# A norm's weight moved into the split weights and its row scale into a Gelu, with the normalised input rebuilt beside the products

## The chip, the cores and the metric

One Trainium2 chip, one of its cores. The metric is the device time of one execution in microseconds (us). The kernel before took 967.4 us, the median of three runs (967.22 to 969.13). Everything is float32; products that must be exact to nearly full float32 are made of three products in the fast fp32r format, from a high part and a low part of each factor.

## The reference

The first steps, which the change touches, and what follows in words:

```python
def rms_norm(x, g):
    xf = x.astype(jnp.float32)
    y = xf * lax.rsqrt(jnp.mean(xf * xf, axis=-1, keepdims=True) + EPS)
    return (y * g.astype(jnp.float32)).astype(x.dtype)

h = rms_norm(x, norm_mix_pre[l])          # x: 512 tokens x 1024 channels
z = h @ w_in                              # 1024 x 10240, split in ten
...
y_s = spatial_gating(jax.nn.gelu(s_u), jax.nn.gelu(s_v), ...)
```

The columns `s_v` of the product are what the kernel makes first; they pass a Gelu and a LayerNorm over channels. The other nine parts of the product feed a gated convolution, a depthwise convolution of 31 taps with LayerNorm, and the spatial gating; three branch products, gates, an output product, a second norm and a squared-ReLU MLP follow.

## The kernel before, in words

Tokens stand in four chunks of 128 (`CH` = 4), channels in eight tiles of 128 (`KT` = 8). Weights come in units of 128 x 1024, streamed by SyncE through two buffers `raw` (L444). ScalarE makes the high part `w_hi` of a unit (`split_hi`, L661, recorded at L659), VectorE the low part `w_lo` = raw - w_hi (`split_lo`, L1027, recorded at L1023); both go into a ring of four (`RING`). A buffer of `raw` is loaded again once the low part of its unit is done. TensorE makes each product as high x high, high x low and low x high (`products`, L1537; L1539, L1541, L1543).

The first stage makes `s_v` by token. Units 0 to 3 hold its first 512 columns, each unit two of the eight channel tiles; units 4 to 7 hold the second 512. For each chunk of x: ScalarE squares and sums (`sum_squares`, L686), GpSimd adds the epsilon and takes the reciprocal root (`inverse_rms`, L552), VectorE multiplies x by the row scale and by the norm's weight, which is loaded as a row spread over all partitions (L1054), TensorE turns the result in eight 128 x 128 pieces into two banks of `ps` (`turn`, L1576), ScalarE and VectorE split the turned halves into `a_hi` and `a_lo` (`turned_hi`, L690; `turned_lo`, L1042). `V_BLOCKS` (L49) is the order by hand of the 16 blocks (chunk, unit) for the first four units, and `V_TURNS` (L51) says behind which block the next chunk is turned. `WARM` and `WARM_AGAIN` are counts of products of ones ahead of and behind the first turns (L1613). Then `token_unit` (L1569) makes units 4 to 7, 24 products each.

After unit 3 and after unit 7 ScalarE passes four banks through the Gelu into `by_token` (L720), and VectorE takes LayerNorm statistics (L1072). Each engine runs its own list in the order written, and waits at semaphores. `a_hi` and `a_lo` are read again by all the units of the next stage, the mixing loop from L1634 on, and by the gates: they are the normalised x, turned, in two parts.

Of the kernel before, what the change touches and what calls it, by code (L numbers as in the profile page):

```python
# [46 lines left out]

WARM, WARM_AGAIN = 20, 6
V_BLOCKS = ((0, 0), (0, 1), (0, 2), (1, 0), (1, 1), (1, 2), (0, 3), (1, 3), (2, 0), (2, 1), (2, 2), (2, 3),  # L49
            (3, 0), (3, 1), (3, 2), (3, 3))  # L50
V_TURNS = {(0, 1): 1, (1, 2): 2, (2, 1): 3}  # L51

# [184 lines left out]

def build(nc, x_d, units_d, cols_d, rows_d, ws_d, bs_d, out_d):
    kept_d = nc.dram_tensor("mixed_kept", (SEQ, D), F32, kind="Internal").ap()
    with ExitStack() as ctx:  # L240
# [64 lines left out]
        ps = ctx.enter_context(nc.psum_tensor("ps", [P, 8, 512], F32))  # L305

        raw_v = over("raw_v", [P, 2, D], "v_tile")
        raw_d = over("raw_d", [P, 2, D], "conf", 2 * D)
# [40 lines left out]
        x_again = sem("x_again")  # L349
        rows_loaded = sem("rows_loaded")  # L350
        rows_again = sem("rows_again")
# [90 lines left out]
        def _(sp):  # L442
# [11 lines left out]
            x_load(1)  # L454
            for slot in range(RAW):
                sp.wait_ge(w_lo_ready, slot + 1)
                load(RAW + slot, slot)
                x_load(2 + slot)
            sp.dma_start(cols[:, :, :], cols_d).then_inc(cols_loaded, 16)
# [197 lines left out]
        def _(act):  # L657
# [31 lines left out]

            def turned_hi(n, c, dst, banks):  # L690

                for g in range(2):
                    act.wait_ge(turned, 2 * n + g + 1)
                    copy_hi(dst[:, 4 * g:4 * g + 4, c * P:(c + 1) * P],
                            ps[:, banks + g, :].rearrange("p (k t) -> p k t", k=4)
                            ).then_inc(act_hi_ready, 1)


            for c in range(CH):
                act.wait_ge(x_loaded[c], 16)  # L700
                sum_squares(c, resid[:, c, :].rearrange("p (b n) -> p b n", b=2),
                            ps[:, 2 * c:2 * c + 2, :])
                if c == 0:
                    split_hi(Count(0))
                elif c < CH - 1:
                    split_hi(Count(c + 1))
                    turned_hi(c, c, a_hi, 2 * c)
                if c == 0:
                    turned_hi(0, 0, a_hi, 0)
                    split_hi(Count(1))  # L710
            turned_hi(CH - 1, CH - 1, a_hi, 2 * (CH - 1))


            for n in range(2 * CH):
                u = Count(U_V + n)
                after(u)
                if n % CH == CH - 1:
# [133 lines left out]
            def x_turned(c):  # L851

                for g in range(2):
                    act.wait_ge(turned, 2 * (CH + c) + g + 1)
# [165 lines left out]
        def _(dve):  # L1020
# [20 lines left out]

            def turned_lo(n, c, hi, dst, banks):  # L1042
                for g in range(2):
                    dve.wait_ge(act_hi_ready, 2 * n + g + 1)
                    lo(dst[:, 4 * g:4 * g + 4, c * P:(c + 1) * P],
                       ps[:, banks + g, :].rearrange("p (k t) -> p k t", k=4),
                       hi[:, 4 * g:4 * g + 4, c * P:(c + 1) * P]).then_inc(act_lo_ready, 1)


            dve.wait_ge(rows_loaded, 16)  # L1050
            for c in range(CH):
                dve.wait_ge(x_loaded[c], 16)
                dve.wait_ge(rstd_ready, c + 1)
                nc.vector.scalar_tensor_tensor(out=by_token[:, c, :], in0=resid[:, c, :],  # L1054
                                               scalar=rstd[:, c:c + 1], in1=row[0], op0=ALU.mult,
                                               op1=ALU.mult).then_inc(normed, 1)
                if c < CH - 1:
                    split_lo(Count(c + 1 if c else 0))
                turned_lo(c, c, a_hi, a_lo, 2 * c)
                if c == 0:  # L1060
                    split_lo(Count(1))

# [334 lines left out]
            for q in range(QUARTERS):  # L1397
# [86 lines left out]
                if q == 0:  # L1484
                    dve.wait_ge(turned, 4 * CH)
                for n, product in enumerate(ORDER[DOWN]):
# [49 lines left out]
        def _(pe):  # L1536
# [49 lines left out]
            def resident_products(first_unit, hi, low, second_hi, second_lo, before_piece, between):  # L1586


                for n, piece in BLOCK_PIECES:
# [13 lines left out]
                    between(n, piece)  # L1603

            def s_v_block(c, n):

                u = Count(U_V + n)
                return token_block(c, n, a_hi, a_lo, w_hi[:, u.ring, :], w_lo[:, u.ring, :], c)

# [8 lines left out]
            pe.wait_ge(consts_ready, 5)  # L1618
            turn(0, 0, 0)
            keep_warm(WARM_AGAIN)  # L1620
            for c, n in V_BLOCKS:
# [5 lines left out]
                if (c, n) in V_TURNS:  # L1627
                    turn(V_TURNS[c, n], V_TURNS[c, n], 2 * V_TURNS[c, n])
# [50 lines left out]
            def turn_between(n, piece):  # L1679
                for c in range(CH - 1):  # L1680
                    if (n, piece) == (BLOCKS.index((c, 1)) + 2, 1):
                        turn(CH + c, c, 2 * c)

# [63 lines left out]
            for q in range(QUARTERS):  # L1747
                for product in ORDER[UP]:
                    for h in range(2):
                        if q == 0 and h == 0:  # L1750
                            pe.wait_ge(x_lo_ready, X_DONE[SET_OF[product]])
                        up_bank_free(q, product, h)
                        up_unit(q, product, h, (lambda: turn(2 * CH - 1, CH - 1, 2 * (CH - 1)))
                                if (q, product, h) == (0, 2, 0) else None)
# [64 lines left out]
```

## Time and profile before

| What | Value |
|---|---|
| median of three runs | 967.4 us |
| the profiled execution | 965.76 us |
| its span | 964.0 us |
| TensorE busy | 953.5 us, 99% |
| VectorE busy | 725.4 us, 75% |
| ScalarE busy | 423.1 us, 44% |
| GpSimd busy | 104.5 us, 11% |
| first product of real weights | at 10.82 us |
| first product of unit 4 | at 36.84 us |
| first product of the mixing loop | at 58.60 us |

Times of rows count from the span's start; the execution's own time is 1.76 us longer than its span. Successive products of 128 x 512 begin 0.227 us apart while each is listed with some 0.39 us, since they are pipelined; so spacing is read from start times. The rest of the page speaks of stages that the change does not touch.

### The profile page before, as it was taken

What the parts mean: (1) busy time and instruction counts of PE and PEld (TensorE: products, weight loads), DVE (VectorE), ACT (ScalarE), POOL (GpSimd) and SP (SyncE); (2) the same over time, 40 slices, a digit from 0 to 9 for tenths busy, and PEclk for the clock granted to TensorE, in tenths of its full rate; (3) what the DMA queues carried; (4) which work ended last, traced back from release to release, by engine and by line L of the source; (5) the groups of instructions that cost most, each with busy time, mean ns of one, the idle gap of its engine ahead of it and who ended that gap; (6) DMA issues with size and microseconds to landing.
All of it is one profiled execution on the core that took longest, in us unless ns stands there. A gap on an engine that the chain in (4) does not pass through costs nothing.

```text
span 964.0 us, 13489 instructions
## 1 busy us (share of the span) xinstructions
PE 953.5 (99%) x4878; PEld 814.0 (84%) x4878; DVE 725.4 (75%) x841; ACT 423.1 (44%) x523; POOL 104.5 (11%) x128
## 2 busy tenths in 40 slices
PE   9999999999999999999999999999999999999996
PEld 7888888888888888888888888899889979989985
DVE  5458888889888888886585444589986886796698
ACT  5433332333233222223365332467735745754674
POOL 1100000001000001113200000131102111111110
PEclk9999999999999999999999999999999999999998
DMA  6323322232332222224235333558999688788964
GB/s 246 96 90 121 104 92 93 91 110 92 95 106 87 88 87 88 87 88 132 90 101 202 109 109 109 196 156 197 281 263 228 186 218 225 173 205 245 258 185 130
DMA packets 39484, 141.28 MB, mean 147 GB/s; under 512 B 4496, under 2 KB 4624, under 8 KB 39440
## 3 DMA queue, kind: packets, MB, share of 16 engines
q1 hardware_dynamic: 30912, 110.27, 33.1%
q0 software_dynamic: 7712, 27.27, 15.4%
q10 hardware_dynamic: 816, 3.15, 0.9%
q8 instruction: 28, 0.46, 0.2%
q14 instruction: 16, 0.13, 0.0%
HBM read 136.47 MB, written 4.19 MB: 146 GB/s over the span
## 4 chain that ended last, share of the span: by engine, by line
PE 96%; DMA 1%; DVE 1%; ACT 1%; issue 1%; POOL 0%; DVEq 0%; ACTq 0%; POOLq 0%
PE ps L1539 26%; PE ps L1543 26%; PE ps L1541 26%; PE ps L1702 6%; PE ps L1704 6%; PE ps L1706 6%; DMA raw_d<-units_in 1%; PE ps L1613 1%; PE ps L1643 1%; PE ps L1582 1%; ACT w_hi L659 0%; DVE w_lo L1023 0%; ACT h_hi L659 0%; PE ps L1641 0%; DVE wide L1391 0%
## 5 line engine op out<-in xcount | busy, mean ns | idle before, releaser
L1539 PE MATMUL ps<-a_hi,w_hi 128*128 128x512 f32 x576 | 225.7, 392 | 0.0
L1541 PE MATMUL ps<-a_lo,w_hi 128*128 128x512 f32 x576 | 224.2, 389 | 0.0
L1543 PE MATMUL ps<-a_hi,w_lo 128*128 128x512 f32 x576 | 224.1, 389 | 0.0
L1023 DVE TENSOR_TENSOR w_lo<-raw,w_hi 128x1024 fp32r<-128x1024 f32 x124 | 153.1, 1237 | 91.4 <-ACT w_hi L659 90.9
L659 ACT ACTIVATE w_hi<-raw 128x1024 fp32r<-128x1024 f32 x124 | 130.2, 1056 | 189.2 <-PE ps L1543 116.8
L1099 DVE SCALAR_TENSOR_TENSOR conf<-glu,cols,conf (+1 forms) x240 | 186.7, 778 | 27.5 <-DVE conf L1099 26.4
L1543 PEld LDWEIGHTS ps<-a_hi,w_lo 128*128 128x128 f32 x576 | 108.2, 188 | 22.7
L1539 PEld LDWEIGHTS ps<-a_hi,w_hi 128*128 128x128 f32 x576 | 108.1, 188 | 22.6 <-issue 0.5
L1541 PEld LDWEIGHTS ps<-a_lo,w_hi 128*128 128x128 f32 x576 | 108.1, 188 | 22.5 <-issue 0.5
L1023 DVE TENSOR_TENSOR w_lo<-glu,w_hi 128x1024 fp32r<-128x1024 f32 x56 | 67.5, 1220 | 34.9 <-ACT w_hi L659 34.8
L1539 PE MATMUL ps<-w_hi,h_hi 128*128 128x512 f32 x224 | 87.9, 392 | 0.7 <-DVE wide L1374 0.6
L1543 PE MATMUL ps<-w_hi,h_lo 128*128 128x512 f32 x224 | 87.3, 390 | 0.0
L1541 PE MATMUL ps<-w_lo,h_hi 128*128 128x512 f32 x224 | 87.3, 390 | 0.0
L659 ACT ACTIVATE w_hi<-glu 128x1024 fp32r<-128x1024 f32 x56 | 58.1, 1052 | 46.9 <-PE ps L1543 20.4
L1702 PE MATMUL ps<-x_plain_hi,w_hi 128*128 128x256 f32 x256 | 72.9, 285 | 0.1
L1704 PE MATMUL ps<-x_plain_lo,w_hi 128*128 128x256 f32 x256 | 72.4, 283 | 0.0
L1706 PE MATMUL ps<-x_plain_hi,w_lo 128*128 128x256 f32 x256 | 72.4, 283 | 0.0
L1702 PE MATMUL ps<-x_diff_hi,w_hi 128*128 128x256 f32 x192 | 54.5, 284 | 0.0
L1706 PE MATMUL ps<-x_diff_hi,w_lo 128*128 128x256 f32 x192 | 54.3, 283 | 0.0
L1704 PE MATMUL ps<-x_diff_lo,w_hi 128*128 128x256 f32 x192 | 54.3, 283 | 0.0
L1539 PEld LDWEIGHTS ps<-w_hi,h_hi 128*128 128x128 f32 x224 | 42.0, 188 | 12.1 <-DVE w_lo L1023 3.0
L1539 PE MATMUL ps<-b_hi,w_hi 128*128 128x512 f32 x128 | 49.9, 390 | 0.0
(171 smaller groups left out, 1609.9 us busy)
## 6 DMA issues: line engine op xcount, KB each, us to landing
raw<-units_in SPq DMA_DIRECT2D x142, 512.0 KB, 3.3
glu<-units_in SPq DMA_DIRECT2D x26, 512.0 KB, 6.8
glu<-units_in POOLq DMA_DIRECT2D x26, 512.0 KB, 8.3
raw_d<-units_in POOLq DMA_DIRECT2D x24, 512.0 KB, 6.6
raw_v<-units_in SPq DMA_DIRECT2D x16, 512.0 KB, 7.5
raw_d<-units_in SPq DMA_DIRECT2D x8, 512.0 KB, 6.3
conf<-x_in SPq DMA_DIRECT2D x4, 512.0 KB, 4.8
conf<-x_in ACTq DMA_DIRECT2D x1, 2048.0 KB, 7.9
```

Source lines behind the costliest of these rows:

```text
L659: return nc.scalar.activation(dst, src, ACT.Copy, scale=scale)
L1023: return nc.vector.tensor_tensor(dst, src, hi, ALU.subtract)
L1099: nc.vector.scalar_tensor_tensor(out=conf[:, tile, :], in0=glu[:, tile, k:k + SEQ], scalar=cols[:, tile, COL_CONF + k:COL_CONF + k + 1], i ...
L1539: nc.tensor.matmul(ps[:, bank, :], left_hi, right_hi, start=first, stop=False, skip_group_check=on_top)
L1541: nc.tensor.matmul(ps[:, bank, :], left_hi, right_lo, start=False, stop=False, skip_group_check=on_top)
L1543: return nc.tensor.matmul(ps[:, bank, :], left_lo, right_hi, start=False, stop=final, skip_group_check=on_top)
L1582: mm = nc.tensor.transpose(ps[:, banks + g, k * P:(k + 1) * P], by_token[:, c, at:at + P], ident[:, :])
L1613: nc.tensor.matmul(ps[:, 7, :], ones[:, :], ones[:, :].unsqueeze(1).to_broadcast([P, CH, P]), start=True, stop=True)
L1643: mm = nc.tensor.matmul(ps[:, 6, c * P:(c + 1) * P], v_tile[:, c, :], ws_raw[:, b, :], start=True, stop=True)
L1702: nc.tensor.matmul(out, w_hi[:, u % RING, w], hi[:, k, :], start=not free and k == 0, stop=False, skip_group_check=free)
L1704: nc.tensor.matmul(out, w_hi[:, u % RING, w], low[:, k, :], start=False, stop=False, skip_group_check=free)
L1706: mm = nc.tensor.matmul(out, w_lo[:, u % RING, w], hi[:, k, :], start=False, stop=k == CH - 1, skip_group_check=free)
```

## The change

x is turned as it is loaded, unscaled (`turn_x`), and its turned parts go into `c_hi` and `c_lo`. The norm's weight is a column for each channel tile (`norm_cols`, a new input of 128 x 8 that lies in `bias`) and is multiplied into the eight units of the first stage while they are split (`scaled_hi`, `scaled_lo`, each in two halves, as a unit holds two channel tiles). The row scale is put into the Gelu's `scale`. The squares are taken later, in place over x.

What the later stages read, `a_hi` and `a_lo`, is made during the second half of the first stage. Four diagonal 128 x 128 matrices of the row scales are put into `y_s`; a full-precision product with ones spreads them over all partitions, behind block (3, 1) (`V_SCALES`); ScalarE copies the result into `u_act`. In four blocks of two tiles, VectorE adds `c_hi` and `c_lo` and multiplies by weight and scale into `plain_x` (over `glu`), ScalarE makes `a_hi` and VectorE `a_lo`. `A_BLOCKS` says after which unit's step each block follows. TensorE waits for all four ahead of the mixing loop.

```diff
-WARM, WARM_AGAIN = 20, 6
+WARM, WARM_AGAIN = 6, 11
-V_TURNS = {(0, 1): 1, (1, 2): 2, (2, 1): 3}
+V_TURNS = {(0, 0): 1, (1, 1): 2, (2, 1): 3}
+V_SCALES = (3, 1)
+A_BLOCKS = {3: (0,), 4: (1,), 5: (2, 3)}
...
             x_load(0)
-            sp.dma_start(row[0], rows_d[ROW_MIX_PRE:ROW_MIX_PRE + 1, :].to_broadcast([P, D])
-                         ).then_inc(rows_loaded, 16)
-            for slot in range(RAW):
+            sp.dma_start(norm_cols, norm_d).then_inc(norm_loaded, 16)
+            load(0, 0)
+            load(1, 1)
+            x_load(1)
...
+            def scaled_hi(n):
+                u = Count(U_V + n)
+                act.wait_ge(raw_loaded[u.raw], u.loads())
+                for b in range(2):
+                    k = 2 * (n % CH) + b
+                    mm = copy_hi(w_hi[:, u.ring, b * HALF:(b + 1) * HALF],
+                                 raw[:, u.raw, b * HALF:(b + 1) * HALF], norm_cols[:, k:k + 1])
+                mm.then_inc(w_hi_ready, 1)
...
+            act.wait_ge(scales_spread, 1)
+            nc.scalar.activation(u_act[:, :], ps[:, CH, :], ACT.Copy).then_inc(scales_kept, 1)
+
+            def a_hi_block(m):
+                at = slice(2 * m, 2 * m + 2)
+                act.wait_ge(x_scaled, m + 1)
+                copy_hi(a_hi[:, at, :], plain_x[:, at, :]).then_inc(a_hi_ready, 1)
...
-                                             ps[:, half * CH + c, :],
-                                             ACT.Gelu_apprx_tanh).then_inc(v_ready, 1)
-                split_hi(u.plus(RING))
+                                             ps[:, half * CH + c, :], ACT.Gelu_apprx_tanh,
+                                             scale=rstd[:, c:c + 1]).then_inc(v_ready, 1)
+                if n < CH:
+                    scaled_hi(CH + n)
+                else:
+                    split_hi(u.plus(RING))
+                for m in A_BLOCKS.get(n, ()):
+                    a_hi_block(m)
...
+            def scaled_block(m):
+                for k in range(2 * m, 2 * m + 2):
+                    nc.vector.tensor_tensor(plain_x[:, k, :], c_hi[:, k, :], c_lo[:, k, :],
+                                            ALU.add).then_inc(x_summed, 1)
+                    dve.wait_ge(x_summed, k + 1)
+                    mm = nc.vector.scalar_tensor_tensor(out=plain_x[:, k, :], in0=plain_x[:, k, :],
+                                                        scalar=norm_cols[:, k:k + 1], in1=u_act[:, :],
+                                                        op0=ALU.mult, op1=ALU.mult)
+                mm.then_inc(x_scaled, 1)
+
+            def a_lo_block(m):
+                at = slice(2 * m, 2 * m + 2)
+                dve.wait_ge(a_hi_ready, m + 1)
+                lo(a_lo[:, at, :], plain_x[:, at, :], a_hi[:, at, :]).then_inc(a_lo_ready, 1)
...
-                split_lo(u.plus(RING))
+                if n < CH:
+                    scaled_lo(CH + n)
+                else:
+                    split_lo(u.plus(RING))
+                if n == CH - 1:
+                    dve.wait_ge(act_lo_ready, 2 * CH)
+                    dve.wait_ge(scales_kept, 1)
+                for m in A_BLOCKS.get(n - 1, ()):
+                    a_lo_block(m)
+                for m in A_BLOCKS.get(n, ()):
+                    scaled_block(m)
...
+                if (c, n) == V_SCALES:
+                    pe.wait_ge(scales_ready, CH)
+                    nc.tensor.matmul(ps[:, CH, :], ones[:, :].bitcast(F32), y_s[:, :], start=True,
+                                     stop=True).then_inc(scales_spread, 1)
+            pe.wait_ge(scales_kept, 1)
             for n in range(CH, 2 * CH):
-                token_unit(Count(U_V + n), n % CH, n // CH, a_hi, a_lo)
+                token_unit(Count(U_V + n), n % CH, n // CH, c_hi, c_lo)
+            pe.wait_ge(a_lo_ready, KT // 2)
```

The rows below are instructions in an engine's order, with the line, the operation, what it writes and reads, and the semaphores that it waits for.

TensorE at its start, before: warming products of ones, the first eight turns of the normalised chunk (`wide`), warming products, and the first product of unit 0.

```order
L1613 MATMUL ps<-ones 128x512 [waits consts_ready]
L1613 MATMUL ps<-ones 128x512 x19
L1582 MATMUL ps<-ident,wide 128x128 [waits normed,consts_ready]
L1582 MATMUL ps<-ident,wide 128x128 x7
L1613 MATMUL ps<-ones 128x512 x6
L1539 MATMUL ps<-w_hi,a_hi 128x512 [waits w_lo_ready,act_lo_ready]
```

TensorE at the same place, now; `conf` is where x is loaded.

```order
L1704 MATMUL ps<-ones 128x512 [waits consts_ready]
L1704 MATMUL ps<-ones 128x512 x5
L1692 MATMUL ps<-ident,conf 128x128 [waits x_loaded0,consts_ready]
L1692 MATMUL ps<-ident,conf 128x128 x7
L1704 MATMUL ps<-ones 128x512 x11
L1621 MATMUL ps<-w_hi,c_hi 128x512 [waits w_lo_ready,act_lo_ready]
```

The turns wait for x itself, 6 products stand ahead of them where 20 stood, and 11 behind them where 6 stood.

VectorE in the second half of the first stage, before: the low parts of units 4 to 8, statistics, the low parts of units 9 to 11, statistics.

```order
L1065 TENSOR_SCALAR cols<-cols 128x8x31 [waits cols_loaded]
L1023 TENSOR_TENSOR w_lo<-raw,w_hi 128x1024 [waits w_hi_ready,unit_done] x5
L1072 BN_STATS bn<-wide 128x6 [waits v_ready] x4
L1023 TENSOR_TENSOR w_lo<-raw,w_hi 128x1024 [waits w_hi_ready,unit_done] x3
L1072 BN_STATS bn<-wide 128x6 [waits v_ready] x4
```

VectorE at the same place, now, from the last half of unit 7's low part to unit 9's; `glu` is where the plain x is built, tile by tile.

```order
L1068 SCALAR_TENSOR_TENSOR w_lo<-raw,bias,w_hi 128x512
L1122 TENSOR_TENSOR glu<-c_hi,c_lo 128x512 [waits scales_kept,act_lo_ready]
L1125 SCALAR_TENSOR_TENSOR glu<-glu,bias,u_act 128x512 [waits x_summed]
L1122 TENSOR_TENSOR glu<-c_hi,c_lo 128x512
L1125 SCALAR_TENSOR_TENSOR glu<-glu,bias,u_act 128x512 [waits x_summed]
L1067 TENSOR_TENSOR w_lo<-raw,w_hi 128x1024 [waits w_hi_ready,unit_done]
L1067 TENSOR_TENSOR a_lo<-glu,a_hi 128x1024 [waits a_hi_ready]
```

A second block of four such rows stands ahead of the statistics, and two blocks ahead of unit 10's low part; before, nothing stood there.

ScalarE at the same place, before: unit 6, the table and the Gelus, units 7 to 10.

```order
L659 ACTIVATE w_hi<-raw 128x1024 [waits unit_done,raw_loaded0]
L720 ACT_TABLE_LOAD
L720 ACTIVATE wide<-ps 128x512 [waits unit_done]
L720 ACTIVATE wide<-ps 128x512 x3
L659 ACTIVATE w_hi<-raw 128x1024 [waits unit_done,raw_loaded1]
```

ScalarE at the same place, now, from the table load to unit 10.

```order
L759 ACT_TABLE_LOAD [waits rstd_ready]
L759 ACTIVATE wide<-ps,rstd 128x512 [waits unit_done]
L759 ACTIVATE wide<-ps,rstd 128x512 x3
L674 ACTIVATE w_hi<-raw,bias 128x512 [waits raw_loaded1]
L674 ACTIVATE w_hi<-raw,bias 128x512
L674 ACTIVATE a_hi<-glu 128x1024 [waits x_scaled]
L674 ACTIVATE w_hi<-raw 128x1024 [waits unit_done,raw_loaded0]
L674 ACTIVATE a_hi<-glu 128x1024 [waits x_scaled]
L674 ACTIVATE w_hi<-raw 128x1024 [waits unit_done,raw_loaded1]
L674 ACTIVATE a_hi<-glu 128x1024 [waits x_scaled] x2
L674 ACTIVATE w_hi<-raw 128x1024 [waits unit_done,raw_loaded0]
```

The high parts of x stand between the high parts of units 7, 8, 9 and 10, and each waits for VectorE's tiles.

## Rows read from the trace of the kernel before

**Rows 1.** The page, part 1: busy time of each engine, its share of the span.

```profile
PE 953.5 (99%) x4878; PEld 814.0 (84%) x4878; DVE 725.4 (75%) x841; ACT 423.1 (44%) x523; POOL 104.5 (11%) x128
```

**Rows 2.** Waits of TensorE behind the first constant, to 60 us: total, times, longest.

```profile
PE ps L1582 <- DVE wide L1054: 0.4, 1, 0.4
PE ps L1539 <- DVE w_lo L1023: 0.3, 2, 0.2
```

**Rows 3.** Windows: length; busy PE, PEld, DVE, ACT, POOL (instructions); clock, DMA share, GB/s.

```profile
0.00:10.82 10.82, 9.42 (x34) 7.30 (x34) 3.16 (x4) 5.30 (x7) 1.78 (x11) 1.00 0.69 242
10.82:36.84 26.02, 25.26 (x121) 20.49 (x121) 14.34 (x16) 10.71 (x17) 4.93 (x10) 1.00 0.43 141
36.84:58.60 21.76, 21.76 (x98) 18.02 (x96) 8.51 (x9) 8.53 (x10) 0.00 (x0) 1.00 0.49 165
```

**Rows 4.** Timeline of the start: start us, length, engine, line, operation.

```profile
1.38 7.16 PE L1613 MATMUL ps<-ones 128*128 128x512 f32 x20 [1.38 <-POOL ones L544]
4.23 1.03 ACT L687 ACTIVATE ps<-conf 128x1024 f32<-128x1024 f32 x1 [2.14 <-DMA conf<-x_in]
6.47 1.29 DVE L1054 SCALAR_TENSOR_TENSOR wide<-conf,rstd,glu 128x1024 f32<-128x1024 f32 x1 [6.47 <-DMA glu<-rows_in]
7.86 1.06 ACT L659 ACTIVATE w_hi<-raw 128x1024 fp32r<-128x1024 f32 x1 [2.48 <-DMA raw<-units_in]
10.82 0.50 PE L1539 MATMUL ps<-w_hi,a_hi 128*128 128x512 f32 x1
```

**Rows 5.** Line L1613, from 3 to 4 and 7 to 8.3 us: ns min/median/max, starts.

```profile
L1613 PE MATMUL ps<-ones x4: 628/628/628, 2.4 to 3.7; 128*128 128x512 f32 x4
L1613 PE MATMUL ps<-ones x7: 387/395/398, 6.8 to 8.1; 128*128 128x512 f32 x7
```

**Rows 6.** Timeline of TensorE around eight turns, and at a full-precision product.

```profile
27.56 0.39 PE L1543 MATMUL ps<-w_hi,a_lo 128*128 128x512 f32 x1
...
28.58 0.48 PE L1539 MATMUL ps<-w_hi,a_hi 128*128 128x512 f32 x1
...
437.41 0.39 PE L1543 MATMUL ps<-c_hi,w_lo 128*128 128x512 f32 x1
437.64 1.02 PE L1663 MATMUL ps<-u_act,mean_of 128*128 128x512 f32 x2
438.72 0.39 PE L1541 MATMUL ps<-a_lo,w_hi 128*128 128x512 f32 x1
```

**Rows 7.** Timeline of TensorE at unit 4's and the mixing loop's first product.

```profile
36.84 0.39 PE L1539 MATMUL ps<-w_hi,a_hi 128*128 128x512 f32 x1
...
58.60 0.39 PE L1539 MATMUL ps<-a_hi,w_hi 128*128 128x512 f32 x1
```

**Rows 8.** Durations by shape, first 80 us; the last two from their own lines.

```profile
L1054 DVE SCALAR_TENSOR_TENSOR wide<-conf,rstd,glu 128x1024 f32<-128x1024 f32 x4 | 5.1, 1284 | 9.8 <-DMA glu<-rows_in 6.5 <-POOL rstd L562 3.4
L756 ACT ACTIVATE y_a<-prod,cols x8: 725/726/729, 82.1 to 318.6; 128x512 f32<-128x512 f32 x8
L1023 DVE TENSOR_TENSOR b_lo<-y_a,b_hi x1: 684/684/684, 91.7 to 91.7; 128x512 fp32r<-128x512 f32 x1
```

**Rows 9.** Timelines of SyncE, ScalarE and VectorE, 35 to 45 us.

```profile
35.60 6.13 SPq L444 DMA_DIRECT2D raw<-units_in  x3
38.84 1.06 ACT L659 ACTIVATE w_hi<-raw 128x1024 fp32r<-128x1024 f32 x1 [3.38 <-DMA raw<-units_in]
41.22 2.07 ACT L720 ACTIVATE wide<-ps 128x512 f32<-128x512 f32 x4
43.14 1.08 ACT L659 ACTIVATE w_hi<-raw 128x1024 fp32r<-128x1024 f32 x1
40.01 1.22 DVE L1023 TENSOR_TENSOR w_lo<-raw,w_hi 128x1024 fp32r<-128x1024 f32 x1 [3.22 <-ACT w_hi L659]
```

**Rows 10.** Timeline of VectorE: four statistics, and three dependent scalings.

```profile
46.95 2.47 DVE L1072 BATCH_NORM_STATS2 bn<-wide 128x6 f32<-128x512 f32 x4
105.77 2.32 DVE L1099 SCALAR_TENSOR_TENSOR conf<-glu,cols,conf 128x512 f32<-128x512 f32 x3
```

More of the change, by code:

```diff
@@ L349, in build @@
         x_again = sem("x_again")
-        rows_loaded = sem("rows_loaded")
+        norm_loaded = sem("norm_loaded")
+        x_turned_ready = sem("x_turned_ready")
+        scales_ready = sem("scales_ready")
+        scales_spread = sem("scales_spread")
+        scales_kept = sem("scales_kept")
+        x_summed = sem("x_summed")
+        x_scaled = sem("x_scaled")
+        a_hi_ready = sem("a_hi_ready")
+        a_lo_ready = sem("a_lo_ready")
         rows_again = sem("rows_again")
@@ L449, in _ @@
             x_load(0)
-            sp.dma_start(row[0], rows_d[ROW_MIX_PRE:ROW_MIX_PRE + 1, :].to_broadcast([P, D])
-                         ).then_inc(rows_loaded, 16)
-            for slot in range(RAW):
+            sp.dma_start(norm_cols, norm_d).then_inc(norm_loaded, 16)
+            load(0, 0)
+            load(1, 1)
+            x_load(1)
+            for slot in range(2, RAW):
                 load(slot, slot)
-            x_load(1)
+            x_load(2)
             for slot in range(RAW):
@@ new lines, in squares @@
+            def squares(c):
+                act.wait_ge(x_loaded[c], 16)
+                act.wait_ge(x_turned_ready, 2 * (c + 1))
+                sum_squares(c, resid[:, c, :], resid[:, c, :])
+            turned_hi(0, 0)
+            act.wait_ge(norm_loaded, 16)
+            scaled_hi(0)
+            scaled_hi(1)
+            turned_hi(0, 1)
+            for g in range(2):
+                turned_hi(1, g)
+            scaled_hi(2)
+            squares(0)
+            for g in range(2):
+                turned_hi(2, g)
@@ new lines, in _ @@
+            scaled_hi(3)
+            squares(1)
+            squares(2)
+            for g in range(2):
+                turned_hi(3, g)
+            squares(3)
+            act.wait_ge(scales_spread, 1)
[4 more added lines that the diff above has]
+                copy_hi(a_hi[:, at, :], plain_x[:, at, :]).then_inc(a_hi_ready, 1)
@@ L853, in x_turned @@
                 for g in range(2):
[L854 removed]
+                    act.wait_ge(turned, 2 * c + g + 1)
                     src = ps[:, 2 * c + g, :].rearrange("p (k t) -> p k t", k=CH)
@@ new lines, in scaled_lo @@
+            def scaled_lo(n):
+                u = Count(U_V + n)
+                dve.wait_ge(w_hi_ready, u.times(1, 1))
+                for b in range(2):
+                    k = 2 * (n % CH) + b
+                    half = slice(b * HALF, (b + 1) * HALF)
+                    mm = lo(w_lo[:, u.ring, half], raw[:, u.raw, half], w_hi[:, u.ring, half],
+                            norm_cols[:, k:k + 1])
+                mm.then_inc(w_lo_ready, 1)
+            turned_lo(0, 0)
+            dve.wait_ge(norm_loaded, 16)
@@ L1051, in _ @@
+            scaled_lo(0)
+            scaled_lo(1)
+            turned_lo(0, 1)
+            for c in range(1, CH):
+                for g in range(2):
+                    turned_lo(c, g)
+                if c < CH - 1:
+                    scaled_lo(c + 1)
+            dve.wait_ge(consts_ready, 5)
             for c in range(CH):
-                dve.wait_ge(x_loaded[c], 16)
                 dve.wait_ge(rstd_ready, c + 1)
-                nc.vector.scalar_tensor_tensor(out=by_token[:, c, :], in0=resid[:, c, :],
-                                               scalar=rstd[:, c:c + 1], in1=row[0], op0=ALU.mult,
-                                               op1=ALU.mult).then_inc(normed, 1)
@@ L1057, in _ @@
[L1057 to L1061, printed above, removed]
+                nc.vector.tensor_scalar(y_s[:, c * P:(c + 1) * P], ident[:, :], rstd[:, c:c + 1], None,
+                                        ALU.mult).then_inc(scales_ready, 1)
+            def scaled_block(m):
[7 more added lines that the diff above has]
+                mm.then_inc(x_scaled, 1)
@@ L1484, in _ @@
                 if q == 0:
-                    dve.wait_ge(turned, 4 * CH)
+                    dve.wait_ge(turned, 2 * CH)
                 for n, product in enumerate(ORDER[DOWN]):
@@ L1603, in resident_products, with turn_x @@
                     between(n, piece)
+            def turn_x(c):
+                pe.wait_ge(x_loaded[c], 16)
+                for g in range(2):
+                    for k in range(4):
+                        mm = nc.tensor.transpose(ps[:, 2 * c + g, k * P:(k + 1) * P],
+                                                 resid[:, c, (4 * g + k) * P:(4 * g + k + 1) * P], ident[:, :])
+                    mm.then_inc(x_turned_ready, 1)
             def s_v_block(c, n):
                 u = Count(U_V + n)
-                return token_block(c, n, a_hi, a_lo, w_hi[:, u.ring, :], w_lo[:, u.ring, :], c)
+                return token_block(c, n, c_hi, c_lo, w_hi[:, u.ring, :], w_lo[:, u.ring, :], c)
             def keep_warm(many):
```

53 lines of the change are left out of this document (22 added, 31 removed).

## The prediction

> **What bounds the kernel now.** I read the page's busy shares first, then TensorE's waits, then the windows, then the timelines of the first 60 us, engine by engine. TensorE is busy for 953.5 us, 99% of the span [rows 1]. Over the first 60 us it waits 1.38 us for the first constant, 0.4 us for a normalised `wide` and 0.3 us for split weights, and nothing else [rows 2, 4]. By stretch, it works through 10.82 to 36.84 with 25.26 of 26.02 us busy and is solid from 36.84 on [rows 3]. So a microsecond that the change saves or adds on TensorE ahead of the mixing loop (which begins at 58.60 [rows 7]) is a microsecond of the whole, unless some later wait of TensorE gives way; there is hardly one to give. Three marks are compared below: the first product of real weights at 10.82 [rows 4], the start of unit 4 at 36.84, and the first product of the mixing loop at 58.60 [rows 7].
>
> **The start.** Before, the chain is x landed (the Square starts at 4.23), reciprocal root on GpSimd, row times row behind a 512 KB load that lands only at 6.47, eight turns, copy, difference [rows 4]. Now the turns wait for x alone. Six warming products, at the 0.43 us from start to start that the early ones show (four begin from 2.4 to 3.7 us), run from 1.38 to about 4.1; the eight turns, whose cost at full clock is 0.8 us (27.56 to 28.58, with eight turns between, less one product of 0.23), cost some 1.75 us at half clock, to 5.95 [rows 4 to 6]. Weights then decide: raw 0 landed by 7.86 with a megabyte (the row and raw 0) behind x; without the row's half, 4.2 + 3.6 / 2 = 6.0 (estimate). ScalarE's two halves with a column as scale: such a 128x512 copy takes 0.726, and pairs overlap by 0.1 to 0.2, so 1.25 us in place of 1.06; VectorE's two halves 1.34, taken from the 1.28 of the same operation at 128x1024 [rows 8]. 6.0 + 1.25 + 1.34 + three hand-overs of 0.05 = 8.7. The 11 warming products reach 8.7 too, if the clock rises at 6.5 as it did before: one at 0.43 and ten at 0.227 behind 5.95. First real product 8.7 against 10.82: 2.1 us saved. The small norm load is hidden behind raw 0.
>
> **Blocks and turns.** The 16 blocks are 96 products of 0.2267 = 21.76 us, and three turns of 0.8 are 2.4. The 26.02 us held 1.86 us more: stalls and restarts around late turned x and late split weights. I find none of these now. By the same durations unit 1's parts are ready at 10.0 against a need at 10.9, chunk 1's first turned half at 11.9 against 12.2, unit 2 at 14.6 against 15.8, unit 3 at 19.2 against 22.0. New is one full-precision product that spreads the row scales: between its neighbours it adds 0.86 us (437.41 to 438.72 less two products) [rows 6]. So 21.76 + 2.4 + 0.86 = 25.0, to 33.7: 1.0 us saved, 3.1 in all.
>
> **The scales' wait.** ScalarE now waits for that product before it splits unit 4. The product ends two blocks (2.72 us) before 33.7; copy 0.6, scaled halves 1.25, VectorE's halves 1.34, hand-overs: unit 4 is ready at about 34.5. Before, TensorE had no wait there [rows 2, 3]. Loss 0.8; unit 4 begins 2.3 us earlier than before.
>
> **The normalised x.** This is the large term. TensorE, at the end of unit 7, now waits for all four `a_lo` blocks, which are made under units 4 to 7. Those give 4 x 5.44 = 21.76 us of cover [rows 7]. Count from the moment unit 4's low part is ready (t = 0), where TensorE too starts unit 4:
> - Unit 6's load needs that buffer: issue 35.60 to the split at 38.84 was 3.2 us, so 3.4 with the hand-over. Scaled halves 1.25, table load 1.3 (38.84 to 41.22 less a split of 1.06), four Gelus 1.95 (41.22 to 43.14), unit 7's scaled halves 1.25: t = 9.15. VectorE's halves for unit 7: 10.5 [rows 8, 9].
> - First block of plain x: two tiles, each an add (0.684 for 128x512) and a dependent scaling (0.775 in a dependent string, 2.32 for three), overlapping by about 0.1: 1.35 a tile, 2.7 a block [rows 8, 10]. t = 13.2.
> - Behind it ScalarE takes block 0's high part and unit 8's, two copies of 1.06; VectorE, in order, stands at unit 8's low part until both are done, then does it and block 0's low part (1.2 each): t = 17.8 [rows 9]. Second block 2.7: 20.5. Statistics 2.47: 22.9 [rows 10]. By then unit 9's high part is there; its low part and block 1's: 25.3. Third and fourth block 5.4: 30.7. ScalarE's last high part and unit 10's, 2.1 and hand-overs: 32.8. Unit 10's low part and the last two of x, 3.6: t = 36.4.
>
> TensorE ends unit 7 at 21.8, so it stands for 14.6 us. Mixing begins at 34.5 + 36.4 = 70.9 against 58.60: 12.3 us later, with the 2.3 saved inside. The extra work was not hidden by idle VectorE time: from 36.84 to 58.60 it was busy for 8.51 of 21.76 us [rows 3], but it gains eight tiles (10.8 us), four low parts (4.8) and a string of waits on ScalarE, whose copies stand in order between unit splits.
>
> **The clock after the stand.** After such a stand the first products may run at 1.2 GHz. The only rows behind an idle engine are those at the start: 628 ns each up to about 6.5 us, 395 later, the granted clock column reading 1.00 throughout; from 1.38 to 6.5 at 0.43 is 12 products, each 0.2 us over the later 0.227, 2.4 us [rows 3, 5]. Bounds 0 (the mid-kernel rows with sub-microsecond waits [rows 2]) to 2.4; I take 2.4, since a stand of 14.6 us is nearer to the start's case. The Trainium skill, "TensorE: Matmul & The Clock Gate" (What's actually happening), says that an idle array falls back to 1.2 GHz and rises once it has been busy again; the start's rows agree, no row here shows a fall in mid-kernel. By that rule the sum is the same, without it 2.4 us less.
>
> After the stand nothing is late: unit 11 is split at once, and statistics and normalisation then stand about where they stood before, counted from the first product of mixing. Nor can lost time be won back, for TensorE had no idle time there to give up.
>
> **Sum.** -2.1 - 1.0 + 0.8 + 14.6 + 2.4 = +14.7 us. The profiled execution took 965.76, 1.6 under the runs' median of 967.4; 980.5 for such an execution, 982 for the median.
>
> **Rivals.**
> - *The whole chain hides.* If ScalarE and VectorE get from t = 0 to the last `a_lo` within 21.8 us, only the 2.3 us at the start are left: 965.1, faster. For it: VectorE was 39% busy in that stretch. Against: VectorE's own work there is 4.0 (units 5 to 7) + 10.8 + 7 x 1.2 + 2.47 = 25.7 us with no wait at all. 3 in 100.
> - *VectorE never waits.* Loads and ScalarE run ahead, and only those 25.7 us count: a stand of 3.9, mixing at 60.2, 1.6 us late; 969.0, or 971.4 with the clock. Against: the high part of unit 8 stands behind that of x in ScalarE's order, and VectorE's next tiles behind the low part of unit 8. 4 in 100.
> - *The clock rises late at the start.* Eight turns now stand among the first seven microseconds, where 20 products stood in a row; if turns don't hold the engine's claim to full clock, the 11 warming products run at half clock, 5.95 + 11 x 0.43 = 10.7, and the 2.1 us at the start are nearly all lost: 984. For it: every early row is plain products, and the turns came only after the rise. Against: the product at 10.82, behind eight turns and six more products, is listed at 0.50 us, not 0.63 [rows 4]. 12 in 100. Beside it stands a rule: the Trainium skill, "TensorE: Matmul & The Clock Gate" (Part 4: PE-mode transpose), says that turns in transpose mode do not raise the clock as products do; by it this rival would be the forecast.
> - *The stand costs no clock.* 979.6; inside the forecast's range, counted with it.
>
> **How the numbers follow.** Forecast, a stand of some 14 us: 80 in 100; its own range is 978 to 986 (chain out by 2 us either way, since a dozen hand-overs are estimates, clock 0 to 2.4). With the late clock at the start, 984, that range holds over 9 in 10 of the two; I give 977 to 986. The measurement tells about 0.2% (1.9 us) from no change. Faster 0.03 (first rival), same 0.02 (the second with a smaller stand), slower 0.95.
>
> **What would show it.** In the profile after: TensorE idle once, some 14 us, ahead of the mixing loop, released by VectorE's `a_lo`; first real product near 8.7; unit 4 waiting under 1 us for `w_lo`; VectorE waiting for ScalarE's `w_hi` of units 8 and 10; a dozen products near 628 ns behind the stand. The forecast is wrong if the wait before mixing is under 8 us, which needs tiles at half of 1.35 us or ScalarE's parts of x done ahead of the unit splits.

## The result, and the profile after

The changed kernel takes 986.24 us (median of six runs, 984.27 to 987.82) against 967.59 us: 1.0197 times the kernel before, 95% interval 1.0182 to 1.0213. It is slower by 18.7 us; the forecast was 982, with a range of 977 to 986 that ends 0.24 us short of the median. The profiled execution took 986.38 us, 20.6 us more than the profiled execution before; its span is 984.7.

Part 1 of the page after, which answers to [rows 1], then TensorE's waits over the first 120 us (total, times, longest), which answer to [rows 2]:

```profile
PE 955.1 (97%) x4871; PEld 814.8 (83%) x4871; DVE 738.5 (75%) x869; ACT 430.5 (44%) x536; POOL 104.9 (11%) x128
```

```profile
PE ps L1621 <- DVE a_lo L1067: 15.2, 1, 15.2
PE ps L1621 <- DVE w_lo L1068: 3.4, 2, 2.7
PE ps L1704 <- POOL ones L559: 1.4, 1, 1.4
```

TensorE is busy as long as before within 2 us; it stands for 15.2 us in one piece, waiting for the last low part of the rebuilt x, and for 3.4 us in two pieces for split weights. The windows of the same stretches as in [rows 3], and one more:

```profile
0.00:10.82 10.82, 6.76 (x26) 5.06 (x26) 2.30 (x4) 4.92 (x7) 1.00 (x9) 1.00 0.67 242
10.82:36.84 26.02, 26.02 (x118) 21.42 (x119) 9.61 (x18) 11.48 (x21) 5.89 (x12) 0.93 0.37 118
36.84:58.60 21.76, 21.00 (x93) 17.10 (x92) 11.98 (x17) 9.81 (x14) 0.00 (x0) 1.00 0.37 116
58.60:80.00 21.40, 6.17 (x19) 4.64 (x18) 18.85 (x29) 8.32 (x10) 0.10 (x1) 0.60 0.23 79
```

The column behind GpSimd's busy time is the granted clock: 0.93 in the second row, 0.60 in the last. TensorE looks fully busy from 10.82 to 36.84, but part of that is spent at 1.2 GHz: the clock column and products listed at 0.63 us tell it, the busy time does not. (At the very start the column does not tell either: it reads 1.00 in the first row, though the first six products take 2.93 us, as slow as those of [rows 5].) The timeline of the start and of the two marks, which answers to [rows 4, 7]:

```profile
5.36 2.74 PE L1704 MATMUL ps<-ones 128*128 128x512 f32 x11
7.77 2.56 ACT L674 ACTIVATE w_hi<-raw,bias 128x512 fp32r<-128x512 f32 x4 [1.97 <-DMA raw<-units_in]
9.21 2.74 DVE L1068 SCALAR_TENSOR_TENSOR w_lo<-raw,bias,w_hi 128x512 fp32r<-128x512 f32 x4 [2.69 <-ACT w_hi L674]
10.77 0.47 PE L1621 MATMUL ps<-w_hi,c_hi 128*128 128x512 f32 x1 [2.67 <-DVE w_lo L1068]
11.80 0.63 PE L1623 MATMUL ps<-w_lo,c_hi 128*128 128x512 f32 x1
...
38.81 0.47 PE L1621 MATMUL ps<-w_hi,c_hi 128*128 128x512 f32 x1 [0.76 <-DVE w_lo L1068]
76.06 0.79 PE L1621 MATMUL ps<-a_hi,w_hi 128*128 128x512 f32 x1 [15.23 <-DVE a_lo L1067]
76.64 0.63 PE L1623 MATMUL ps<-a_lo,w_hi 128*128 128x512 f32 x1
```

Unit 0's split starts at 7.77, where it started at 7.86 before: the row of 512 KB left the queue, and unit 0 came no earlier. The warming products end near 8.1, TensorE idles for 2.67 us, and after a few products the clock falls: 0.63 us at 11.80, as long as the first products of [rows 5]. Unit 4 begins at 38.81 against 36.84, the mixing loop at 76.06 against 58.60. Behind the stand products are listed at 0.63 us again.

The stand's own chain, ScalarE and VectorE between unit 7's split and the last low part:

```profile
48.52 1.41 DVE L1068 SCALAR_TENSOR_TENSOR w_lo<-raw,bias,w_hi 128x512 fp32r<-128x512 f32 x2 [3.54 <-ACT w_hi L674]
49.85 0.68 DVE L1122 TENSOR_TENSOR glu<-c_hi,c_lo 128x512 f32<-128x512 f32 x1
50.57 0.75 DVE L1125 SCALAR_TENSOR_TENSOR glu<-glu,bias,u_act 128x512 f32<-128x512 f32 x1
51.24 0.69 DVE L1122 TENSOR_TENSOR glu<-c_hi,c_lo 128x512 f32<-128x512 f32 x1
52.74 1.06 ACT L674 ACTIVATE a_hi<-glu 128x1024 fp32r<-128x1024 f32 x1 [4.32 <-DVE glu L1125]
53.71 1.04 ACT L674 ACTIVATE w_hi<-raw 128x1024 fp32r<-128x1024 f32 x1
54.86 1.23 DVE L1067 TENSOR_TENSOR w_lo<-raw,w_hi 128x1024 fp32r<-128x1024 f32 x1 [2.14 <-ACT w_hi L674]
56.00 1.22 DVE L1067 TENSOR_TENSOR a_lo<-glu,a_hi 128x1024 fp32r<-128x1024 f32 x1
...
73.47 2.35 DVE L1067 TENSOR_TENSOR a_lo<-glu,a_hi 128x1024 fp32r<-128x1024 f32 x2
```

ScalarE waits 4.32 us for VectorE's tiles, then VectorE 2.14 us for ScalarE's unit 8, which stands behind x's high part. Over the four units (38.81 to 60.57) VectorE is busy for 12.35 of 21.76 us, and still the chain ends at 75.8.

### The profile page after: what moved, and what is told of

Read it like the earlier page. It is cut to its first block, busy times and chain, and to the rows that moved or that the text cites. A ratio compares the mean times of both kernels' runs of the same rounds, so it can differ in the third digit from the quotient of the medians.

```text
span 984.7 us, 13521 instructions
## 1 busy us (share of the span) xinstructions
PE 955.1 (97%) x4871; PEld 814.8 (83%) x4871; DVE 738.5 (75%) x869; ACT 430.5 (44%) x536; POOL 104.9 (11%) x128
## 3 DMA queue, kind: packets, MB, share of 16 engines
q0 software_dynamic: 7712, 27.27, 15.2%
## 4 chain that ended last, share of the span: by engine, by line
PE 84%; DMA 6%; DVE 5%; ACT 2%; issue 2%; POOL 0%; SPq 0%; DVEq 0%; ACTq 0%
PE ps L1621 23%; PE ps L1623 23%; PE ps L1625 23%; PE ps L1799 4%; PE ps L1801 4%; PE ps L1803 4%; DMA raw_d<-units_in 3%; DMA glu<-units_in 2%; DVE w_lo L1067 2%; ACT w_hi L674 1%; DMA raw<-units_in 1%; PE ps L1740 1%; DVE glu L1125 1%; DVE glu L1122 0%; DVE h_lo L1067 0%
## 5 line engine op out<-in xcount | busy, mean ns | idle before, releaser
L1621 PE MATMUL ps<-a_hi,w_hi 128*128 128x512 f32 x576 | 226.5, 393 | 15.2 <-DVE a_lo L1067 15.2
L1181 DVE SCALAR_TENSOR_TENSOR conf<-glu,cols,conf (+1 forms) x240 | 186.9, 779 | 27.5 <-DVE conf L1181 26.4
L1067 DVE TENSOR_TENSOR w_lo<-raw,w_hi 128x1024 fp32r<-128x1024 f32 x116 | 143.4, 1239 | 76.6 <-ACT w_hi L674 76.2
L674 ACT ACTIVATE w_hi<-raw 128x1024 fp32r<-128x1024 f32 x116 | 121.5, 1054 | 169.6 <-PE ps L1625 108.6
```

The source lines that it names most:

```text
L674: return nc.scalar.activation(dst, src, ACT.Copy, scale=scale)
L1067: return nc.vector.tensor_tensor(dst, src, hi, ALU.subtract)
L1181: nc.vector.scalar_tensor_tensor(out=conf[:, tile, :], in0=glu[:, tile, k:k + SEQ], scalar=cols[:, tile, COL_CONF + k:COL_CONF + k + 1], i ...
L1621: nc.tensor.matmul(ps[:, bank, :], left_hi, right_hi, start=first, stop=False, skip_group_check=on_top)
```

## The experiments

Times are medians, ratios are against the kernel before on the same chip. The diffs show the main lines of each run, `...` stands for others, and remarks behind `#` are not in the code. The kernel before took 966.84 to 967.29 us beside the runs below and 967.59 beside the change, so a difference between a run and the change carries up to 0.8 us of that. Single executions of one kernel differ by up to 8 us, much of it in the MLP: from its first to its last start of the products that open a row (the ones that were at L1702) it took 279.6 us in the profile before, 281.0 in the one after, and between 278.9 and 285.0 in the runs below, whatever their edit. So where a run's edit ends ahead of the MLP, the marks (first real product, unit 4, first product of mixing, first product of the MLP) say more than the whole.

### Is the rebuilt x the whole of the stand?

```diff
-                copy_hi(c_hi[...], ps[:, 2 * c + g, :])    # and c_lo, and the products on them
+                copy_hi(a_hi[...], ps[:, 2 * c + g, :])    # and a_lo
-A_BLOCKS = {3: (0,), 4: (1,), 5: (2, 3)}
+A_BLOCKS = {}
-            pe.wait_ge(a_lo_ready, KT // 2)
```

> The turned x goes straight into a_hi and a_lo and nothing is rebuilt, so the later stages read x without the norm's weight and row scale (that part of the computation is left out). Theory (the string of tiles, copies and low parts on VectorE and ScalarE is the whole of TensorE's stand ahead of the mixing loop): the 15.2 us stand and the 2.1 us at half clock behind it go, 986.2 - 17.4 = 969 us, within 1.5. Rival (the stand only hides that the splits of units 8 to 11 or the statistics are late as well): a stand of over 5 us stays ahead of or in the first tile of mixing, 975 us or more.

968.49 us, ratio 1.0013 (0.9999 to 1.0027): 17.7 us less than the change. TensorE's waits of over 0.1 us in the whole execution:

```profile
PE ps L1704 <- POOL ones L559: 1.4, 1, 1.4
PE ps L1621 <- DVE w_lo L1068: 1.2, 2, 0.8
PE ps L1621 <- DVE wide L1456: 0.7, 1, 0.7
```

No stand ahead of mixing and none in its first tile. The rebuilding costs all that the change lost, within the differences between executions; what is left of the change is no faster than before.

### Why does unit 0 land late?

```diff
             load(0, 0)
+            sp.wait_ge(raw_loaded[0], 16)
             load(1, 1)
```

> SyncE issues the load of unit 1 and the next two loads of x only when unit 0 has landed. Theory (four loads in flight share the engines, so unit 0's landing is late because of those behind it): unit 0 lands by 6.0 us in place of 7.7, the first real product begins by 9.3, TensorE's idle time ahead of it is under 1 us, the clock does not fall, and the whole is 982.5 us. Rival (unit 0's landing is set by what stands ahead of it or by a fixed latency): unit 0 lands at 7.5 to 7.8 as before, first product at 10.8 or later, 986 us or more.

983.77 us, ratio 1.0168 (1.0138 to 1.0199), 2.5 us less than the change; the two intervals overlap, so the marks must decide. ScalarE's first split and TensorE's first real product:

```profile
6.47 1.34 ACT L675 ACTIVATE w_hi<-raw,bias 128x512 fp32r<-128x512 f32 x2 [0.55 <-DMA raw<-units_in]
9.48 0.47 PE L1622 MATMUL ps<-w_hi,c_hi 128*128 128x512 f32 x1 [1.15 <-DVE w_lo L1069]
12.70 0.47 PE L1622 MATMUL ps<-w_hi,c_hi 128*128 128x512 f32 x1 [0.57 <-DVE w_lo L1069]
```

Unit 0 is there at 6.5, not 7.7, with nothing ahead of it changed. One execution of each would not show that the loads behind it are the cause: in the seven traces that issue the loads as the change does (the change and the runs that leave the start's loads alone), unit 0's split begins anywhere from 6.52 to 8.02, in the four with a hold from 6.11 to 6.49. What was moved by then decides. The windows to unit 0's landing, of the change and of this run (the last figure is GB/s):

```profile
0.00:7.72 7.72, 6.34 (x25) 4.98 (x25) 0.69 (x1) 1.88 (x2) 1.00 (x9) 1.00 0.70 243
0.00:6.42 6.42, 5.04 (x18) 3.94 (x19) 0.47 (x1) 1.88 (x2) 1.00 (x9) 1.00 0.50 164
```

That is 1.88 MB against 1.05, and the first chunk of x and unit 0 together are 1.05: in the change some 0.8 MB of the loads behind unit 0 went ahead of its last bytes. Its 6.5 and the first product at 9.48 miss the expected 6.0 and 9.3 a little, the idle time is 1.15 and not under 1, the whole 983.77 and not 982.5; no product near 630 ns follows. The hold has a price, 0.57 us for unit 1.

### What do the two falls of the clock cost?

```diff
-WARM, WARM_AGAIN = 6, 11
+WARM, WARM_AGAIN = 6, 23
```

> 23 warming products behind the first turns in place of 11, so that TensorE has no idle time ahead of the first real product. Theory (the 2.7 us of idle time lowered the clock from 12.1 to 15.5 us, and that cost 1.7 us of TensorE's own time): the first real product stays at 10.8 within 0.3, no product near 630 ns behind it, unit 4 begins at 37.1 in place of 38.8, and the whole is 984.5 us. Rival (the slow stretch only fills time in which TensorE would wait for turned x or split weights): unit 4 begins at 38.5 or later, 986 us.

985.55 us, ratio 1.0178 (1.0153 to 1.0202). TensorE's first real product and its first of unit 4:

```profile
11.13 0.39 PE L1621 MATMUL ps<-w_hi,c_hi 128*128 128x512 f32 x1
37.45 0.47 PE L1621 MATMUL ps<-w_hi,c_hi 128*128 128x512 f32 x1 [0.76 <-DVE w_lo L1068]
```

Unit 4 begins 1.36 us earlier, though the longer warming starts unit 0 0.36 us later (expected within 0.3): the stretch between takes 26.32 in place of 28.04 us, 1.72 less, as expected. Other runs agree: in the three that idle for only 0.44 to 1.72 us ahead of unit 0 (no rebuild, products in the stand, order) the clock did not fall and the stretch takes 26.4 us; in the run with early adds TensorE idled for 2.61 us, the clock fell, and it takes 28.03. The whole moved by less (0.7 of 1.7 us). In the profile the rest went behind the stand, where products at 1.2 GHz lasted longer than in the change:

```profile
80.13 0.63 PE L1621 MATMUL ps<-a_hi,w_hi 128*128 128x512 f32 x1
80.56 0.47 PE L1623 MATMUL ps<-a_lo,w_hi 128*128 128x512 f32 x1
```

From mixing's first product (74.85) to the MLP's (657.26) it took 582.4 us, the change 581.5.

```diff
+            pe.wait_ge(v_ready, CH)    # the first Gelus are done
+            for _ in range(64):    # products of ones, in bank 0
+                nc.tensor.matmul(ps[:, 0, :], ones[:, :], ...)
             pe.wait_ge(a_lo_ready, KT // 2)
```

> 64 products of ones during TensorE's stand ahead of the mixing loop. Theory (the stand lowers the clock, and the first 4.3 us of mixing at half clock cost 2.1 us): the first products of mixing are listed at 390 ns, the loop still begins at about 76.1, and the whole is 984.1 us. Rival (VectorE and ScalarE are behind after the stand, so that TensorE would wait for splits in that time anyhow): 986 us within 0.5.

985.27 us, ratio 1.0176 (1.015 to 1.0203), 1 us where 2.1 were expected. TensorE at the end of the stand:

```profile
58.62 14.68 PE L1729 MATMUL ps<-ones 128*128 128x512 f32 x64
73.92 0.49 PE L1621 MATMUL ps<-a_hi,w_hi 128*128 128x512 f32 x1 [0.62 <-DVE a_lo L1067]
74.25 0.40 PE L1623 MATMUL ps<-a_lo,w_hi 128*128 128x512 f32 x1
```

Mixing runs at full clock from its first product. From there to the MLP's first product it takes 579.7 us (73.92 to 653.6), as before (58.60 to 638.2: 579.6), while the change takes 581.5 (76.06 to 657.6): 1.9 us is the price in this execution. It varies: by the same marks it is 1.4 us in the run with unit 0 alone, 1.5 with early adds and 2.8 with the longer warming. The loop did not begin at 76.1 but at 73.9, since in this execution unit 0 happened to land 0.4 us earlier and the clock had not fallen at the start. The MLP, 284.1 us here, ate most of what the marks had gained.

### Order or amount?

```diff
+ACT_STEPS = "u4 u5 a0 u6 a1 u7 g0 a2 u8 a3 u9 u10 g1 u11".split()
+DVE_STEPS = "u4 u5 x0 x1 u6 a0 a1 u7 x2 x3 u8 a2 a3 u9 s0 u10 u11".split()
```

A letter is a step (u a unit's split, a a part of x, g four Gelus, x two tiles of plain x, s the statistics), the number says which; the lists stand in place of the loops over units on ScalarE and VectorE.

> The same work in another order in the second half of the first stage: ScalarE copies x's first two high parts ahead of units 6 and 7, the Gelus come behind unit 7, the statistics behind unit 9, and VectorE builds two blocks at a time. Theory (the stand comes from the order, in which each engine stands behind the other's step): by the measured steps (1.35 to 1.41 a scaled unit, 2.78 a block of two tiles, 1.15 a low part) the last a_lo is ready 21.0 us after unit 4's low part, against 21.8 of cover, so the stand is under 1 us and the whole 969 us. Rival (it is the amount of VectorE's work that doesn't fit under four units): the stand stays at 4 us or more, 973 us or more.

968.78 us, ratio 1.0014 (0.9999 to 1.0029): 17.5 us less than the change, with the same instructions. VectorE's two pairs of x's low parts, and TensorE's first product of mixing:

```profile
43.94 2.36 DVE L1068 TENSOR_TENSOR a_lo<-glu,a_hi 128x1024 fp32r<-128x1024 f32 x2
54.24 2.35 DVE L1068 TENSOR_TENSOR a_lo<-glu,a_hi 128x1024 fp32r<-128x1024 f32 x2
...
57.84 0.39 PE L1618 MATMUL ps<-a_hi,w_hi 128*128 128x512 f32 x1
```

The last `a_lo` ends at 56.6, unit 7 at 57.8: hidden by 1.2 us. Unit 4's low part was ready at about 35.9, so the string took 20.7 us where 37 stood. VectorE has no idle time from 34.4 to 61: the amount just fits, once it stands for nobody.

```diff
+            dve.wait_ge(act_lo_ready, 2 * CH)
+            for k in range(KT):    # ahead of unit 4's split, and no longer in scaled_block
+                nc.vector.tensor_tensor(plain_x[:, k, :], c_hi[:, k, :], c_lo[:, k, :],
+                                        ALU.add).then_inc(x_summed, 1)
```

> The order as in the change, but the eight adds of the turned parts run ahead of unit 4's split, where VectorE idles for 7.8 us, so that 8 x 0.69 = 5.5 us of its work leave the string. Theory (every step of the string counts in full, order unchanged): the stand goes from 15.3 to about 9.8 us, the whole to 980.5 us. Rival (amount decides, and what is left fits): the stand is under 4 us, 973 us or less. Third way (the adds were hidden behind ScalarE's copies): stand of 14 us or more, 985 us.

981.58 us, ratio 1.013 (1.0094 to 1.0165). TensorE's wait ahead of mixing:

```profile
70.43 0.79 PE L1624 MATMUL ps<-a_hi,w_hi 128*128 128x512 f32 x1 [9.60 <-DVE a_lo L1067]
```

The stand went from 15.23 to 9.60 us, by 5.63, for the 5.5 us of adds: in the change's order the adds count in full. Both runs are needed to read it: less work shortens the string by that work, the right order alone removes the stand.

### A version faster than both

Early adds, an order that goes with them, and the scales' product two blocks earlier:

```diff
-V_SCALES = (3, 1)
+V_SCALES = (2, 3)
+ACT_STEPS = "u4 u5 a0 a1 u6 a2 u7 a3 g0 u8 u9 u10 g1 u11".split()
+DVE_STEPS = "u4 u5 x0 x1 a0 x2 u6 a1 x3 u7 a2 a3 u8 s0 u9 u10 u11".split()
```

> Both, and the scales' product behind block (2, 3) in place of (3, 1), so that ScalarE is free when unit 0 is done. Theory: no stand ahead of mixing, no wait of TensorE at unit 4 (0.76 us before), mixing begins 21.8 us behind unit 4; the whole is 968 us. Rival (the adds in front of unit 4's low part, or the earlier scales, make TensorE wait elsewhere): a wait of over 0.5 us at unit 4 or behind block (2, 3), 969.5 us or more.

966.19 us, ratio 0.999 (0.9976 to 1.0004), where 968 was expected: not told apart from the kernel before. TensorE has no wait at unit 4 and none ahead of mixing; its profile was its longest execution, with 285.0 us in the MLP, and at the start unit 0 came late (8.02), TensorE idled for 2.90 us and the clock fell. The next run takes up the start:

```diff
-WARM, WARM_AGAIN = 6, 11
+WARM, WARM_AGAIN = 6, 16
             load(0, 0)
+            sp.wait_ge(x_loaded[0], 16)
             load(1, 1)
```

> As the run before, and the loads behind unit 0's are issued only when the first chunk of x has landed, with 16 warming products behind the turns in place of 11. Theory (loads in flight share the engines): unit 0 lands at 6.4 to 6.6 us, the first real product begins at 9.4, unit 1 lands by 8.0 so that its 0.6 us wait seen with the other hold is gone; 966.5 us. Rival (the start can't be had earlier without a later wait): unit 4 begins no earlier than in the run before it, 968 us.

965.29 us, ratio 0.9979 (0.9967 to 0.999). ScalarE's splits of units 0 and 1, TensorE's first real product:

```profile
6.28 1.34 ACT L676 ACTIVATE w_hi<-raw,bias 128x512 fp32r<-128x512 f32 x2 [0.32 <-DMA raw<-units_in]
10.07 1.33 ACT L676 ACTIVATE w_hi<-raw,bias 128x512 fp32r<-128x512 f32 x2 [2.46 <-DMA raw<-units_in]
9.33 0.42 PE L1620 MATMUL ps<-w_hi,c_hi 128*128 128x512 f32 x1
```

Unit 0 lands at 6.3, the first product comes at 9.33 without idle time; unit 1 missed the expected 8.0 by two microseconds, with two loads of x behind it, and TensorE waited 0.45 us for x and 0.55 for unit 1.

```diff
             x_load(1)
+            sp.wait_ge(raw_loaded[1], 16)
             x_load(2)
```

> As the run with the held loads, and the third chunk of x is issued only when unit 1 has landed, so that two loads are in flight in place of three behind unit 0. Theory (loads in flight share the engines, each lands later the more there are): unit 1 lands by 9.0 us in place of 10.0, TensorE's waits for x's second chunk (0.45 us) and unit 1's low part (0.55 us) go, the mixing loop begins 1.0 us earlier; 964.3 us. Rival (the waits move on to the third chunk's turns or unit 2): mixing begins no more than 0.3 us earlier, 965.3 us.

965.83 us, ratio 0.9986 (0.9966 to 1.0005). Unit 1's split starts at 7.83, and the two waits are gone, but mixing begins at 57.63 in place of 58.03, only 0.4 us earlier, since a wait moved to unit 2:

```profile
7.83 1.34 ACT L677 ACTIVATE w_hi<-raw,bias 128x512 fp32r<-128x512 f32 x2 [0.38 <-DMA raw<-units_in]
17.62 0.47 PE L1621 MATMUL ps<-w_hi,c_hi 128*128 128x512 f32 x1 [1.01 <-DVE w_lo L1071]
```

That is nearer to the rival than to the theory.

```diff
-WARM, WARM_AGAIN = 6, 16
+WARM, WARM_AGAIN = 6, 13
...
+                    if b == 0:
+                        mm.then_inc(half_ready, 1)    # ScalarE's first half alone
...
-                dve.wait_ge(w_hi_ready, u.times(1, 1))
                 for b in range(2):
+                    if b == 0:
+                        dve.wait_ge(half_ready, n + 1)
+                    else:
+                        dve.wait_ge(w_hi_ready, u.times(1, 1))
```

> As the run before it, and VectorE starts on a scaled unit's first half when ScalarE has done that half, not both; 13 warming products in place of 16. Theory (unit 0's halves stand on the path to the first real product): first real product at 8.7 in place of 9.3 us, the mixing loop 0.6 us earlier than in the run before, 963.7 us. Rival (unit 1 or x's second chunk sets the pace from there): the first product is earlier, the mixing loop not, 964.3 us.

964.67 us, ratio 0.9971 (0.9955 to 0.9988): faster than the kernel before by 2.6 us, and the lowest median here, though its interval overlaps those of the two runs before it. The first real product, unit 2's low part, and the first product of mixing:

```profile
9.51 0.39 PE L1627 MATMUL ps<-w_hi,c_hi 128*128 128x512 f32 x1
15.35 1.42 DVE L1074 SCALAR_TENSOR_TENSOR w_lo<-raw,bias,w_hi 128x512 fp32r<-128x512 f32 x2 [1.89 <-ACT w_hi L678]
56.90 0.39 PE L1627 MATMUL ps<-a_hi,w_hi 128*128 128x512 f32 x1
```

Mixing begins at 56.90, 0.7 us earlier than in the run before, but not for the reason expected: the first real product came at 9.51, held by the 13 warming products, which took 3.85 us where 16 took 3.92 in the run before, as the clock rose later here. What went was the wait for unit 2, whose halves overlap now too: VectorE starts on it 0.76 us behind ScalarE, where it was 1.37.

## Why the prediction missed, step by step

The direction, the place and the cause of the loss were as forecast: one stand ahead of the mixing loop, released by `a_lo`, from two engines that take turns in a fixed order. The size fell 4 us short of the runs' difference (14.7 against 18.7) and 5.9 short of that between the two profiled executions. Unit 4 was to begin 2.3 us earlier than before and began 2.0 later: 4.3 of those 5.9. By its steps, in the profile:

- **The start: wrong.** The step "without the row's half, 4.2 + 3.6 / 2 = 6.0" took landing as bytes in line, so that a load taken out ahead brings those behind it forward. Unit 0 landed at 7.7; some 0.8 MB of the loads behind it took the room. The first real product came at 10.77 in place of 8.7, 2.1 us more, and nothing was saved where 2.1 was forecast. The run with unit 0 alone moves no other bytes and has it at 6.5, still 0.5 over the estimate; in no trace with the change's loads does its split begin before 6.52. The warming products missed on the other side: they were to reach 8.7 with a clock that rises at 6.5, but the clock rose earlier and they ended at 8.1, which makes the idle time 0.6 us longer.
- **Blocks and turns: wrong by what followed from it.** They were to save 1.0 us and lost 1.3 (27.28 us without the next step's wait, against 26.02 before): 28.04 us from the first product to unit 4, where 25.0 and the 0.8 of the next step made 25.8. The clock's fall behind TensorE's idle 2.67 us is 1.72 of the missing 2.2, shown by the longer warming and by the runs without the idle time; the forecast held the warming products to fill the time. The other 0.5 was not taken apart.
- **The scales' wait: right,** 0.76 us against 0.8.
- **The normalised x: right,** and the largest term: a stand of 15.2 us against 14.6, the string from unit 4's start to mixing 37.25 against 36.4. The difference is in the small steps, as in a scaled unit of 1.34 and 1.41 us in place of 1.25 and 1.34, and four Gelus listed at 2.43 in place of 2.07. Order as its cause was argued in the forecast and is shown now, by the two runs on order and amount.
- **The clock after the stand: right,** 1.9 us against 2.4, and 1.4 to 2.8 over four traces.
- **After the stand nothing late: right** up to the MLP. The MLP took 1.4 us more in the profiled execution; since it varies as much between executions of other edits, the change is not shown to be the cause. Why it varies stays open.

Of the rivals, the late clock at the start had its time (984) nearest, but not its mechanism: behind six products and eight turns, the 11 warming products took 2.74 us together, full clock. The Trainium skill, "TensorE: Matmul & The Clock Gate" (Part 4: PE-mode transpose), has it that turns in transpose mode don't bring the engine to full clock. No run here tests that alone, since six products stand ahead of the turns. In this trace the clock had risen by the end of the turns, so they did not stand in its way; in the run with halves it rose only during the warming products, so the rival is not excluded for every execution. What cost clock was the fall after idle time, which [rows 5] could not show in mid-kernel: the rows at 11.80 and 76.64 now do, and the run with products in the stand shows it gone. The Trainium skill describes this fall on the same page, "TensorE: Matmul & The Clock Gate" (What's actually happening); the trace agrees, with 0.63 us a product behind the stand of 15.2 us.

## What to carry to other kernels

Work moved under idle time must be laid out as a string of steps, with every wait between the engines and everything else that stands in their order; busy shares (VectorE 39% here) say only that room exists, and here the same instructions in another order were hidden. A load taken out of a queue need not bring the next one forward where the loads behind take the room: hold those back until the first has landed, and look at what then waits. Where TensorE has to wait for a time, count the clock behind the wait as well as the wait.

## What the runs showed of the hardware that was not expected

A load's landing can depend on the loads issued after it. From issue to landing of unit 0, first in the change, then with the others held until x's first chunk had landed; then of unit 1 with two loads of x behind it, and with one, unit 0 being still in flight ahead of it:

```profile
DMA to landing us min/median/max: 6.0/6.0/6.0
...
DMA to landing us min/median/max: 4.5/4.5/4.5
DMA to landing us min/median/max: 5.9/5.9/5.9
DMA to landing us min/median/max: 3.6/3.6/3.6
```

All are of 512 KB on one queue, and each is one execution. With the change's own order unit 0 took 4.7 to 6.2 us in seven traces, with a hold 4.3 to 4.7 in four. The number of loads behind is not all: in the run with unit 0 alone, unit 1 had the same two loads of x behind it but nothing ahead of it, and landed in 3.3 us. What sets the spread stays open.

And an idle stretch of 2.67 us on TensorE was followed by products at 1.2 GHz, from 11.80 us, as were 2.61 us with early adds and 2.90 in the first combined version, while 1.15 us in the run with unit 0 alone, and 1.61 and 1.72 in two others, were not.
